# Forgetting attention: values in two zero-padded tiles and three value passes, instead of stacked halves that are moved and joined

### What does this kernel compute?

```python
def _fox_mixer(h, w_in, f_bias, w_out):            # h: (1, 1024, 1024)
    proj = h @ w_in
    q, k, v, f_logit = jnp.split(proj, [HD, 2 * HD, 3 * HD], axis=-1)
    ...
    cum = jnp.cumsum(jax.nn.log_sigmoid(f_logit + f_bias), axis=1)
    def block(args):                                # 128 queries at a time
        qb, cb, i = args
        s = jnp.einsum('bqhd,bkhd->bhqk', qb, k) * HEAD_DIM ** -0.5
        s = s + cb[..., None] - cum_k[:, :, None, :]
        s = jnp.where((k_pos[None, :] <= q_pos[:, None])[None, None], s, NEG_INF)
        p = jax.nn.softmax(s, axis=-1)
        return jnp.einsum('bhqk,bkhd->bqhd', p, v)
    ...
    return o @ w_out
```

### Which lines change?

The values of a head go into two tiles, one with the high and one with the low halves. A head uses the 64 columns of its own half (columns 0 to 63 for even heads, 64 to 127 for odd ones), and the other 64 are zeros that GpSimd writes once, ahead of its part of the attention. Three matmuls per tile of keys take the place of two (high by high, high by low, low by high), all summed into the same 256 columns of bank 6, on the partitions on which `o_hi` and `o_lo` want the result. Both are now made from PSUM; the moving copy, the join, their tiles and semaphores are gone. The product of the two low parts, which the stacked tile had brought along, is no longer computed. A value pass now waits until the result of the last one has been split (`o_free`), where it had waited for the join.

```diff
-        fox_values = [at(f"fox_values{i}", 48 + 4 * i, [P, TT, P], F32R) for i in range(2)]
-        v_low_part = [at(f"v_low_part{i}", 56 + i, [P, 2 * P]) for i in range(2)]
-        joint = [at(f"joint{i}", 58 + i, [P, 2 * P]) for i in range(2)]
+        fox_v_hi = [at(f"fox_v_hi{i}", 48 + 8 * i, [P, TT, P], F32R) for i in range(2)]
+        fox_v_lo = [at(f"fox_v_lo{i}", 52 + 8 * i, [P, TT, P], F32R) for i in range(2)]
...
+        fox_out = bank[O_BANK][:, 0:2 * P]
...
                     for r in range(2):
-                        sp.dma_start(fox_operands(u, e)[3][:, :, rows(r)].bitcast(FP32),
+                        sp.dma_start(fox_operands(u, e)[3 + r][:, :, rows(e)].bitcast(FP32),
                                      a.v[r][bass.ds(pi * P, P), :, rows(e)])\
                             .then_inc(a.v_in[e], 16)
...
+            def zero_values():
+
+                pool.wait_ge(gate_stored, 16)
+                for t in fox_first[3:]:
+                    nc.gpsimd.memset(t[:, :, rows(1)].bitcast(FP32), 0.0).then_inc(v_zeroed, 1)
+                pool.wait_ge(mm_done, 2 * C_O1)
+                for e in (1, 0):
+                    for t in (fox_v_hi[e], fox_v_lo[e]):
+                        nc.gpsimd.memset(t[:, :, rows(1 - e)].bitcast(FP32), 0.0).then_inc(v_zeroed, 1)
...
             def result_high(a, u, e, s, pi):
                 g = a.group(s)
                 pb = bank[O_BANK]
+                act.wait_ge(a.pv_done, a.groups * u + g + 1)
                 if a.fox:
-
-                    act.wait_ge(fox_joined, a.groups * u + g + 1)
                     apart(act)
                     nc.scalar.activation(o_hi[rows(e), bass.ds(pi, 1), 2 * P * g:2 * P * (g + 1)],
-                                         joint[g % 2][rows(e), :].unsqueeze(1), ACT.Copy).then_inc(a.oh_done, 1)
+                                         fox_out[rows(e), :].unsqueeze(1), ACT.Copy).then_inc(a.oh_done, 1)
...
-            def move(a, u, e, s, pi):
-
-                g = a.group(s)
-                act.wait_ge(a.pv_done, a.groups * u + g + 1)
-                nc.scalar.activation(v_low_part[g % 2][rows(0), :], bank[O_BANK][rows(1), 0:2 * P], ACT.Copy)\
-                    .then_inc(fox_moved, 1)
...
-                    if done := a_done(a, pi, i - 1 if a.fox else i, first):
+                    if done := a_done(a, pi, i, first):
                         result_high(a, *done)
-                    if a.fox and (done := a_done(a, pi, i, first)):
-                        move(a, *done)
...
-                    V.tensor_tensor(o_lo[at0], joint[g % 2][rows(e), :].unsqueeze(1), o_hi[at0].bitcast(FP32),
+                    V.tensor_tensor(o_lo[at0], fox_out[rows(e), :].unsqueeze(1), o_hi[at0].bitcast(FP32),
                                     ALU.subtract).then_inc(a.o_free, 1)
...
-            def join(a, u, e, s, pi):
-
-                g = a.group(s)
-                dve.wait_ge(fox_moved, a.groups * u + g + 1)
-
-                wait(dve, a.o_free, a.groups * u + g - 1)
-                V.tensor_tensor(joint[g % 2][rows(e), :], bank[O_BANK][rows(0), 0:2 * P], v_low_part[g % 2][rows(0), :],
-                                ALU.add).then_inc(fox_joined, 1)
...
-                    if done := a_done(a, pi, i - 1 if a.fox else i, first):
+                    if done := a_done(a, pi, i, first):
                         result_low(a, *done)
-                    if a.fox and (done := a_done(a, pi, i, first)):
-                        join(a, *done)
...
-                wait(pe, fox_joined if a.fox else a.o_free, a.groups * u + g)
+                wait(pe, a.o_free, a.groups * u + g)
                 if g == 0:
+                    if a.fox:
+                        pe.wait_ge(v_zeroed, 2 if isinstance(u, int) and u == 0 else 6)
...
-                        T.matmul(pb[:, cs], v[:, vt, :], ph[:, pt, cs], start=i == 0, stop=False)
-                        last = T.matmul(pb[:, cs], v[:, vt, :], pl[:, pt, cs], start=False, stop=i == len(terms) - 1)
+                        T.matmul(pb[:, cs], vh[:, vt, :], ph[:, pt, cs], start=i == 0, stop=False)
+                        T.matmul(pb[:, cs], vh[:, vt, :], pl[:, pt, cs], start=False, stop=False)
+                        last = T.matmul(pb[:, cs], vl[:, vt, :], ph[:, pt, cs], start=False,
+                                        stop=i == len(terms) - 1)
```

More of the change, by code:

```diff
@@ L72, in trunk @@
         fox_first = [at("fox_first_q_hi", 112, [P, SEQ], F32R), at("fox_first_q_lo", 116, [P, SEQ], F32R),
-                     at("fox_first_k", 120, [P, SEQ], F32R), at("fox_first_v", 124, [P, TT, P], F32R)]
+                     at("fox_first_k", 120, [P, SEQ], F32R), at("fox_first_v_hi", 124, [P, TT, P], F32R),
+                     at("fox_first_v_lo", 108, [P, TT, P], F32R)]
         swa_q = [at("swa_q0", 16, [P, GQ, SEQ], F32R), at("swa_q1", 64, [P, GQ, SEQ], F32R)]
@@ L328, in trunk @@
         cum_in = [sem(f"fox_cum_in{e}") for e in range(2)]
-        fox_moved = sem("fox_moved")
-        fox_joined = sem("fox_joined")
+        v_zeroed = sem("v_zeroed")
         swa_row = sem("swa_row")
@@ L377, in fox_operands @@
                 return fox_first
-            return [b[e] for b in (fox_q_hi, fox_q_lo, fox_k, fox_values)]
+            return [b[e] for b in (fox_q_hi, fox_q_lo, fox_k, fox_v_hi, fox_v_lo)]
         w_in_view = {"swa": swa_w_in[0].rearrange("(k p) n -> p k n", p=P),
@@ L573, in pair_norms @@
                         norm_probs(a, *ahead)
+            def zero_values():
[6 more added lines that the diff above has]
+                        nc.gpsimd.memset(t[:, :, rows(1 - e)].bitcast(FP32), 0.0).then_inc(v_zeroed, 1)
             def attention(a):
+                if a.fox:
+                    zero_values()
                 for s in range(a.ahead["norm"]):
@@ L734, in pair_act @@
                         exps(a, *ahead)
-                    if done := a_done(a, pi, i - 1 if a.fox else i, first):
+                    if done := a_done(a, pi, i, first):
                         result_high(a, *done)
-                    if a.fox and (done := a_done(a, pi, i, first)):
-                        move(a, *done)
                 if last:
-                    if a.fox:
-                        move(a, 2 * pi + 1, 1, a.steps - 1, pi)
                     result_high(a, 2 * pi + 1, 1, a.steps - 1, pi)
@@ L1079, in pair_dve @@
                         inverse(a, *ahead)
-                    if done := a_done(a, pi, i - 1 if a.fox else i, first):
+                    if done := a_done(a, pi, i, first):
                         result_low(a, *done)
-                    if a.fox and (done := a_done(a, pi, i, first)):
-                        join(a, *done)
                 if last:
-                    if a.fox:
-                        join(a, 2 * pi + 1, 1, a.steps - 1, pi)
                     result_low(a, 2 * pi + 1, 1, a.steps - 1, pi)
@@ L1469, in pv @@
                     terms = [(k, k, slice(0 if k < t else P, 2 * P)) for k in range(t + 1)]
-                    ph, pl, v = fox_p_hi[par], fox_p_lo[par], fox_operands(u, e)[3]
+                    pb = fox_out
+                    ph, pl, (vh, vl) = fox_p_hi[par], fox_p_lo[par], fox_operands(u, e)[3:]
                     for i, (vt, pt, cs) in enumerate(terms):
-                        T.matmul(pb[:, cs], v[:, vt, :], ph[:, pt, cs], start=i == 0, stop=False)
-                        last = T.matmul(pb[:, cs], v[:, vt, :], pl[:, pt, cs], start=False, stop=i == len(terms) - 1)
+                        T.matmul(pb[:, cs], vh[:, vt, :], ph[:, pt, cs], start=i == 0, stop=False)
+                        T.matmul(pb[:, cs], vh[:, vt, :], pl[:, pt, cs], start=False, stop=False)
+                        last = T.matmul(pb[:, cs], vl[:, vt, :], ph[:, pt, cs], start=False,
+                                        stop=i == len(terms) - 1)
                 else:
```

### What does the profiler show before the change?

One profiled execution on the slowest core, in us unless ns is written; L12 is line 12 of the kernel. 1 busy time (PEld: TensorE's weight loads), 2 busy tenths in 40 slices (PEclk: granted clock), 3 DMA queues, 4 the chain that ended last, 5 costly groups with the idle time before them and its releaser, 6 DMA issues.

```text
span 2527.8 us, 33472 instructions
## 1 busy us (share of the span) xinstructions
PE 2426.9 (96%) x11716; PEld 2012.1 (80%) x11716; DVE 1201.2 (48%) x1932; ACT 803.5 (32%) x1576; POOL 346.0 (14%) x247
## 2 busy tenths in 40 slices
PE   4998999999999999999999899999999999999998
PEld 3776778888888888887888788878888888888887
DVE  7797954333233323344533499974333223323332
ACT  3116953211012112233222289973222112111223
POOL 3232422000000000021000156642000000000012
PEclk8999999999999999999999999999999999999999
DMA  5258431111111111122443677742111111111112
GB/s 187 84 174 202 91 101 50 42 50 50 50 50 42 51 49 50 47 89 82 151 149 125 192 180 174 173 127 74 43 50 50 50 41 50 46 54 50 42 47 79
DMA packets 277137, 220.44 MB, mean 87 GB/s; under 512 B 63297, under 2 KB 252097, under 8 KB 275921
## 3 DMA queue, kind: packets, MB, share of 16 engines
q1 hardware_dynamic: 259168, 171.07, 25.4%
q10 hardware_dynamic: 17904, 48.53, 5.3%
HBM read 169.18 MB, written 50.40 MB: 87 GB/s over the span
## 4 chain that ended last, share of the span: by engine, by line
PE 84%; DVE 9%; ACT 3%; issue 2%; ACTq 1%; POOL 1%; DMA 0%; SPq 0%; DVEq 0%
PE psum L1327 25%; PE psum L1328 25%; PE psum L1329 25%; PE psum L1455 2%; DVE work_b L1219 2%; PE psum L1473 2%; PE psum L1474 1%; PE psum L1422 1%; PE psum L1423 1%; DVE neg_max L1006 1%; DVE swa_p_lo L1042 1%; DVE o_lo L1056 1%; DVE start_h L1185 1%; DVE ssq L1195 1%; POOL score L567 1%
## 5 line engine op out<-in xcount | busy, mean ns | idle before, releaser
L1327 PE MATMUL psum<-h_hi,w_hi 128*128 128x512 f32 x1984 | 778.3, 392 | 14.4 <-DVE w_lo L936 14.4
L1329 PE MATMUL psum<-h_hi,w_lo 128*128 128x512 f32 x1984 | 774.0, 390 | 0.0
L1328 PE MATMUL psum<-h_lo,w_hi 128*128 128x512 f32 x1984 | 774.0, 390 | 0.0
L1327 PEld LDWEIGHTS psum<-h_hi,w_hi 128*128 128x128 f32 x1984 | 373.9, 188 | 96.3 <-issue 17.5
L1328 PEld LDWEIGHTS psum<-h_lo,w_hi 128*128 128x128 f32 x1984 | 374.0, 188 | 78.0 <-issue 1.0
L1329 PEld LDWEIGHTS psum<-h_hi,w_lo 128*128 128x128 f32 x1984 | 373.6, 188 | 78.2
L630 ACT ACTIVATE w_hi<-w_raw 128x1024 fp32r<-128x1024 f32 x188 | 197.3, 1049 | 449.9 <-PE psum L1329 444.6
L936 DVE TENSOR_TENSOR w_lo<-w_raw,w_hi 128x1024 fp32r<-128x1024 f32 x188 | 239.3, 1273 | 133.7 <-ACT w_hi L630 128.0
L1327 PE MATMUL psum<-hid_hi,w_hi 128*128 128x512 f32 x704 | 273.9, 389 | 0.0
L1328 PE MATMUL psum<-hid_lo,w_hi 128*128 128x512 f32 x704 | 273.9, 389 | 0.0
L1329 PE MATMUL psum<-hid_hi,w_lo 128*128 128x512 f32 x704 | 273.9, 389 | 0.0
(11 more groups left out here) (153 smaller groups left out, 3028.3 us busy)
## 6 DMA issues: line engine op xcount, KB each, us to landing
w_raw<-in_ffn_w_gate_up SPq DMA_DIRECT2D x88, 512.0 KB, 3.7
w_raw<-in_ffn_w_down SPq DMA_DIRECT2D x32, 448.0 KB, 3.7
w_raw<-in_fox_w_in SPq DMA_DIRECT2D x24, 512.0 KB, 4.0
x_t<-x_scr SPq DMA_DIRECT2D x8, 1024.0 KB, 6.9
w_raw<-in_ffn_w_down SPq DMA_DIRECT2D x16, 512.0 KB, 3.9
fox_qk_hi<-part_hi ACTq DMA_DIRECT2D x16, 512.0 KB, 2.6
fox_qk_lo<-part_lo ACTq DMA_DIRECT2D x16, 512.0 KB, 3.8
cum_all<-cum_scr SPq DMA_DIRECT2D x16, 512.0 KB, 7.7
```

The costliest lines, as they stand in the source:

```text
L1327: T.matmul(bank[2 * p + h], w_hi[p][:, k, :], mh[:, k, half(h)], start=k == 0, stop=False)
L1328: T.matmul(bank[2 * p + h], w_hi[p][:, k, :], ml[:, k, half(h)], start=False, stop=False)
L1329: last = T.matmul(bank[2 * p + h], w_lo[p][:, k, :], mh[:, k, half(h)], start=False, stop=k == n - 1)
```

### What were the times without the change?

| | before |
|---|---|
| time, median of 3 runs | 2530.69 us (2530.47 to 2532.89) |
| profiled execution | 2529.8 us, span 2527.8 us |
| TensorE matmuls busy | 2426.9 us (96%), 11716 instructions |
| VectorE busy | 1201.2 us (48%) |
| ScalarE busy | 803.5 us (32%) |
| GpSimd busy | 346.0 us (14%) |
| first and last `o_lo` of this attention written from `joint` | 1456.7 and 1702.5 us |

### What was predicted before the run?

VectorE was taken as fullest before, TensorE as the limit after: 2.25 us a head added, at most 1.9 absorbed, so 6 us more, or 21 with half the slack kept; 14 taken. Predicted 2545 us, between 2533 and 2560.

### Faster or slower?

The edit cost 0.79% of the run time.

| | before | after |
|---|---|---|
| time, median of 6 runs | 2531.28 us (2530.47 to 2532.89) | 2551.07 us (2550.16 to 2554.13) |
| profiled execution's span | 2527.8 us | 2552.1 us |
| TensorE matmuls | 11716, busy 2426.9 us | 12036, busy 2465.9 us |
| VectorE busy | 1201.2 us | 1174.3 us |
| ScalarE busy | 803.5 us | 777.3 us |

The ratio is 1.0079 (95% interval 1.0068 to 1.0091): slower by 19.8 us, inside the predicted range and above its middle. The attention went from 262.7 to 283.3 us, 20.6 us more; what follows it took 827.2 us before and 827.0 after. The profiled executions differ by 24.3 us because that of after also reached the attention 3.9 us later.

A forecast was written before the change was run, and what follows sets the result against it.

The forecast's parts named there:

- would leave the bound: Forgetting attention: about 1.6 us of 15.0 a head off VectorE, 1.5 of 14.6 off ScalarE; neither then bounds the stage.
- The cost of the pass: Value matmuls: 20 more a head on TensorE, 16 wide at 0.12 us, 4 narrow at 0.08: 2.25 us, 36 in total.
- The slack: TensorE in the attention: 0.9 us a head visibly free plus time hidden at gaps, at most 1.9 us to absorb added matmuls.
- some six gaps: TensorE's idle gaps in a head of the attention: about six, each hiding some 0.16 us, the overlap of two records.
- the 14 us that I named: Whole kernel: the slowdown chosen, between 6 us with all slack used and 21 us with half kept.
- My alternative with half of the slack kept: Attention stage: if half of TensorE's slack stays unused, 1.3 us more a head, 21 us in total.
- The new wait: Value passes: each waits until ScalarE and VectorE empty the only bank, two steps as before, so some gaps stay; unsized.
- The small terms: Attention's edges: GpSimd zeroing before its first normalisation, at most 1 or 2 us once; the last head's changes cancel.
- The other side: Attention: TensorE's gaps come from VectorE's saturation alone and are larger; head 15.0 us, kernel about 2524; chance of faster 0.08.

### Why was the prediction right, and where it was off?

**The main cause.** The kernel became slower by 19.8 us (ratio 1.0079, 1.0068 to 1.0091) because TensorE got 20 more matmuls a head, 320 in all, in a stage where it had little time left. The change without its third value pass took 2517.4 us, with it 2551.1, and with a fourth 2585.7: a head takes 14.50, 16.63 and 18.74 us, and took 15.28 before. So the third pass costs 2.13 us a head, 34 us in all, and some 14 us of them were paid by the rest of the change, which is a gain by itself: the attention took 262.7 us before, 248.9 without the third pass and 283.3 with it.

**What pays the 14 us.** I said that the join, 4 x 0.412 us of VectorE a head, and the move, 4 x 0.381 us of ScalarE, would leave the bound. That held, and VectorE was the engine. With an idle VectorE instruction of 0.489 us put behind each result of the change without its third pass, 4 a head, waited for by nobody, the kernel took 2530.9 us, the time of the kernel before; ScalarE's share put back as well made 2532.4. The idle instruction is longer than the join was, 0.489 us against 0.412; scaled down, its effect is an estimated 0.83 us a head, and the kernel before was slower by 0.78. So neither the chain of waits through move and join nor their place in the order is needed to explain the time before.

**The cost of the pass.** I had 16 x 0.12 + 4 x 0.08 = 2.25 us a head. From start to start the value matmuls took 4.86 us a head before and 7.19 after: 2.33 us. The wide ones follow at 0.12 us, as the trace before had them; the narrow ones, which I had estimated at 0.08, take about 0.11. This is the term that carried the forecast, and its error is 0.08 us a head, 1.3 us of the whole.

**The slack, the term that was mis-sized.** I reckoned that TensorE had at most 1.9 us of slack a head, 0.9 of visible idle time and 0.16 us hidden behind each of some six gaps, and the 14 us that I named mean 2.25 - 14/16 = 1.4 us of it used up. Used up were 2.33 - 1.35 = 0.98 us. The step that failed is the count of gaps: there were not six in a head but one, of 1.28 and 0.76 us in turn, ahead of one value matmul. Over a whole pair of heads TensorE's records left 1.05 us a head free before and 0.29 after, so 0.76 us came out of visible idle time and 0.2 us was hidden, about what one gap hides. All the slack of the kernel before was about 1.2 us a head, an estimate from the kernel with four passes, whose TensorE is idle for 0.06 us a head: 18.74 us less the 9.56 - 4.86 us of its two extra passes leaves 14.04, against 15.28. My alternative with half of the slack kept gave 21 us, near the 19.8 measured, but by luck in its middle step: it uses up 0.95 us of 1.9, where the runs show 0.98 used of 1.2. The forecast's direction and range held because the cost of the pass was nearly right, and because the slack, too large by about half, was not taken whole.

**The new wait.** I gave as reason for gaps that stay that a value pass waits until the last result is split out of its only bank. The wait is there: the one gap that TensorE still has in a head, 0.29 us, is put down to it, and with two passes it is 0.5 us. It kept about a quarter of the slack, so it can account for 16 x 0.29 = 4.6 us of the 19.8 at most, an estimate. It isn't what made the kernel slower: without the third pass the wait is longer, and the kernel faster than before.

**The small terms.** The zeroing on GpSimd cost nothing that shows: from the first score matmul to the first normalisation it took 4.8 us before (1437.9 to 1442.7) and 4.7 after (1441.8 to 1446.5). What follows the attention took the same time, 827.2 and 827.0 us.

**The other side.** I named 2524 us in case TensorE's gaps came from VectorE's saturation alone and were larger than read. Neither half held in full. With move and join gone and VectorE busy 26.64 us of 29.00, half of the visible idle time was still there, 0.5 of 1.05 us a head. And for a head of 15.0 us with three passes the gaps would have had to take in 15.28 + 2.33 - 15.0 = 2.6 us, and they took in 0.98.

### What carries over to other kernels?

Where two engines are nearly full, work moved from the fuller to the other is worth only the distance to the next bound: 1.65 us a head taken off VectorE bought 0.78 us, and TensorE then charged 2.13 us of the 2.33 that the added matmuls issue. Read the second engine's slack over a whole period of the stage, here a pair of heads, and list its gaps one by one: here there was one a head, of 1.05 us on average, and what it hid besides came once. Hold the added work against that before trading an elementwise instruction for matmuls. Giving the old load back as idle work that nobody waits for tells load from dependence.

### What did the runs show of the hardware?

VectorE and GpSimd can shut each other out of SBUF. A VectorE subtraction of 64x256 with both inputs in SBUF takes 0.40 us; started 0.15 us into a GpSimd multiplication of 1.89 us that reads SBUF it took 2.02 us and ended 0.28 us after it. The other way round, GpSimd's 128x896 multiplication, in each head started 0.05 or 0.16 us into such a subtraction, averages 1842 ns in the kernel before, and 1682 in the kernel after, where the subtraction reads PSUM and never took over 0.430 us. Groups from 1490 to 1690 us, before and then after:

```profile
L561 POOL TENSOR_TENSOR score<-score,inv_l 128x896 f32<-128x896 f32 x13 | 23.9, 1842 | 17.7 <-DVE inv_l L1023 17.7
```

```profile
L561 POOL TENSOR_TENSOR score<-score,inv_l 128x896 f32<-128x896 f32 x12 | 20.2, 1682 | 33.3 <-DVE inv_l L1022 33.3
```

The Trainium skill, "SBUF — State Buffer", section "Who interferes with whom", says that a VectorE instruction with two SBUF inputs contends with a GpSimd instruction that reads SBUF, that one with at most one SBUF input outside the two-port modes does not, and that whoever started first keeps the other out for the whole instruction. All three agree with the traces here, with one reserve on the last: GpSimd's multiplication grew by 0.10 or 0.24 us, 0.13 us less than what was left of the subtraction when it started; spans on GpSimd are rough. The change removed this hazard in passing, by reading the result from PSUM. It was worth little to the kernel before, where the long hold occurred once, but it came up in both kernels that kept the joined tile and shifted the work around it. With the join cut to 16 of its 256 columns it came once a head, and that kernel took 2542.8 us, slower than before in spite of the shorter join. With a third pass in the old layout it came in every other head, 7 times in the 64 subtractions; the subtraction averaged 631 ns and the kernel took 2561.8 us, 10 us more than the changed kernel. Seven holds of 1.6 to 1.7 us are 12 us. That the collision makes those 10 us fits the rows but was not isolated.
